# Gate parts and turned choice from one product per group, in a two-layer diffusion trunk with routed experts

### What does this kernel compute?

```python
def moe_ffn(h, w_router, b_router, w_gate, w_up, w_down, ws_gate, ws_up, ws_down):
    t = h.reshape(-1, shp[-1])
    s = jax.nn.sigmoid((t @ w_router).astype(jnp.float32))
    sel = s + b_router.astype(jnp.float32)
...
    _, eidx = lax.top_k(jnp.where(emask, sel, -jnp.inf), TOP_K)
    w_sel = jnp.take_along_axis(s, eidx, axis=1)
    w_sel = w_sel / jnp.sum(w_sel, axis=-1, keepdims=True) * ROUTED_SCALE
    gates = jnp.zeros((T, N_EXPERTS), jnp.float32).at[jnp.arange(T)[:, None], eidx].set(w_sel)
    hid = jax.nn.silu(jnp.einsum('td,edf->tef', t, w_gate)) * jnp.einsum('td,edf->tef', t, w_up)
    routed = jnp.einsum('tef,efd->td', hid * gates[:, :, None].astype(hid.dtype), w_down)
    shared = (jax.nn.silu(t @ ws_gate) * (t @ ws_up)) @ ws_down
    return (routed + shared).reshape(shp)
```

### Which lines change?

`scatter_prep` held four products for a visit: for each group a transpose of `pick` (128 columns, bf16, in PSUM columns 0 to 127), and for each group a product of `pick` with the 6 gate columns, both groups summed in PSUM columns 128 to 133. Afterwards it holds one product for each group, of `pick` with 134 columns: the 6 gate columns and, directly behind them, a 128x128 identity. Each group has its own 134 fp32 columns in PSUM. GpSimd writes the identity into all four `pick` buffers once in a layer, behind its clearing of buffers. VectorE copies `put` from fp32 columns and sums the gate parts over both groups and three parts (6 values in place of 3). TensorE's wait for GpSimd's clearing stands before the first preparation and no longer behind the shared expert. `pick` grows by 1 KB a partition; two routing buffers move into a region that is free at that time.

```diff
-    pick = sb("pick", [P, 2, NG, P + 8], bf16)
+    pick = sb("pick", [P, 2, NG, P + 6 + P], bf16)
...
-    selm = sb("sel_masked", [P, NG, N_EXP])
-    found = sb("found", [P, NG, N_EXP])
+    selm = sb("sel_masked", [P, NG, N_EXP], at=mb_at + 8192)
+    found = sb("found", [P, NG, N_EXP], at=mb_at + 8704)
...
-                nc.gpsimd.memset(slot_gate[:, :], 0.0).then_inc(cleared, 1)
+                nc.gpsimd.memset(slot_gate[:, :], 0.0)
+                pool.wait_ge(consts16, 3)
+                pool.wait_ge(kv_out, 64 * (l + 1))
+                nc.gpsimd.tensor_copy(pick[:, :, :, P + 6:].rearrange("p u g t -> p (u g) t"),
+                                      ident16[:, :].unsqueeze(1).to_broadcast([P, 2 * NG, P])).then_inc(cleared, 1)
...
                 def scatter_prep(u):
 
                     for g in range(NG):
-                        nc.tensor.transpose(PS[:, 4, 64 * g:64 * (g + 1)].bitcast(bf16), pick[:, u % 2, g, 0:P], ident16[:, :])
-                    for g in range(NG):
-                        last = mm(PS[:, 4, 128:134], pick[:, u % 2, g, 0:P], pick[:, u % 2, g, P:P + 6],
-                                  start=g == 0, stop=g == NG - 1, skip_group_check=True)
+                        last = mm(PS[:, 4, g * (P + 6):(g + 1) * (P + 6)], pick[:, u % 2, g, 0:P], pick[:, u % 2, g, P:P + 6 + P],
+                                  start=True, stop=True, skip_group_check=True)
                     last.then_inc(S["put_mm"], 1)
...
                 overflow_places()
+                pe.wait_ge(cleared, l + 1)
                 scatter_prep(0)
                 shared_down()
-                pe.wait_ge(cleared, l + 1)
                 for b in range(FIXED):
                     visit(0, b, FIXED_TILES)
...
                 def slots_of(u, bounds):
 
-                    v.tensor_copy(put[:, u % 2, :].rearrange("p (g t) -> p g t", g=NG),
-                                  PS[:, 4, 0:128].rearrange("p (g t) -> p g t", g=NG).bitcast(bf16))
+                    placed = PS[:, 4, 0:NG * (P + 6)].rearrange("p (g c) -> p g c", g=NG)
+                    v.tensor_copy(put[:, u % 2, :].rearrange("p (g t) -> p g t", g=NG), placed[:, :, 6:])
                     for e, rows_ in enumerate((slice(0, bounds), slice(bounds, P))):
                         last = v.tensor_reduce(slot_gate[rows_, u % 2:u % 2 + 1],
-                                               PS[rows_, 4, 128 + 3 * e:131 + 3 * e], AX.X, ALU.add)
+                                               placed[rows_, :, 3 * e:3 * e + 3], AX.XY, ALU.add)
                     last.then_inc(S["slots_done"], 1)
```

### What did one profiled run look like?

The page is one execution under the profiler, slowest core; times in us unless marked ns, Lnnn a source line. Parts: engine busy times, 40 slices in busy tenths (PEclk is TensorE's granted clock), DMA queues, the critical chain, the costliest instruction groups (busy, mean ns, idle before and its releaser), DMA issues.

```text
span 1412.0 us, 30289 instructions
## 1 busy us (share of the span) xinstructions
PE 1340.9 (95%) x12298; PEld 731.7 (52%) x12298; DVE 466.5 (33%) x1110; ACT 333.7 (24%) x594; POOL 64.9 (5%) x89
## 2 busy tenths in 40 slices
PE   4889989999999999999979997999999999999996
PEld 2667745444544544454448774545444544454453
DVE  0536481222222222222256457322222222222223
ACT  1425451111111111111153455111111111111111
POOL 0211010000000000000023002000000000000000
PEclk8899999999999999999999998999999999999999
DMA  9889468999999999999794944699999999999990
GB/s 368 306 339 376 157 253 360 396 410 405 407 399 404 410 400 412 412 391 406 294 339 172 366 172 180 273 397 402 411 391 413 403 398 420 400 398 417 396 407 32
DMA packets 86294, 497.42 MB, mean 352 GB/s; under 512 B 7728, under 2 KB 7728, under 8 KB 36336
## 3 DMA queue, kind: packets, MB, share of 16 engines
q1 hardware_dynamic: 84416, 491.58, 86.7%
q0 software_dynamic: 1840, 5.31, 1.0%
HBM read 494.24 MB, written 2.62 MB: 352 GB/s over the span
## 4 chain that ended last, share of the span: by engine, by line
PE 89%; DVE 3%; ACT 3%; DMA 3%; SPq 1%; issue 1%; POOL 1%; POOLq 0%; ACTq 0%
PE PS L880 31%; PE PS L911 16%; PE PS L855 13%; PE PS L682 11%; PE PS L872 9%; DMA weights<-in_w_in 3%; PE PS L823 2%; PE PS L899 1%; PE PS L703 1%; PE PS L844 1%; ACT weights_split L986 1%; SPq L390 1%; DVE h L1216 1%; PE PS L862 1%; ACT h L993 1%
## 5 line engine op out<-in xcount | busy, mean ns | idle before, releaser
L880 PE MATMUL PS<-weights,gathered 128*32 128x512 f32 (+1 forms) x3968 | 451.3, 592 | 0.0
L880 PEld LDWEIGHTS PS<-weights,gathered 128*32 128x32 f32 (+1 forms) x3968 | 133.6, 111 | 306.3 <-issue 306.3
L911 PE MATMUL PS<-weights,hiddenT 128*32 128x512 f32 (+1 forms) x1984 | 233.0, 595 | 0.0
L855 PEld LDWEIGHTS PS<-pick,x_parts 128*128 128x128 bf16 x3168 | 177.2, 98 | 54.7 <-issue 54.7
L855 PE MATMUL PS<-pick,x_parts 128*128 128x128 bf16 x3168 | 188.3, 219 | 0.0
L1542 DVE SCALAR_TENSOR_TENSOR hidden<-PS,slot_gate,silu 128x256 f32<-128x256 f32 x64 | 31.0, 484 | 397.8 <-ACT silu L1106 397.8
L1113 ACT ACTIVATE y_hi<-PS 128x512 fp32r<-128x512 f32 x128 | 76.4, 597 | 295.9 <-PE PS L911 295.9
L1552 DVE TENSOR_TENSOR y_lo<-PS,y_hi 128x512 fp32r<-128x512 f32 x128 | 88.5, 692 | 140.1 <-ACT y_hi L1113 140.1
L682 PE MATMUL PS<-weights_split,hT_high 128*128 128x512 f32 x448 | 114.5, 411 | 12.9 <-ACT hT_high L967 6.2
L1106 ACT ACTIVATE silu<-PS 128x256 f32<-128x256 f32 x64 | 24.5, 383 | 417.5 <-PE PS L880 417.5
L911 PEld LDWEIGHTS PS<-weights,hiddenT 128*32 128x32 f32 (+1 forms) x1984 | 60.5, 110 | 116.0 <-issue 114.6
(11 more groups left out here) (268 smaller groups left out, 942.3 us busy)
## 6 DMA issues: line engine op xcount, KB each, us to landing
weights<-in_w_gate SPq DMA_DIRECT2D x128, 1024.0 KB, 7.7
weights<-in_w_up SPq DMA_DIRECT2D x128, 1024.0 KB, 11.7
weights<-in_w_down SPq DMA_DIRECT2D x128, 1024.0 KB, 9.2
weights<-in_w_ada SPq DMA_DIRECT2D x24, 2048.0 KB, 13.6
weights<-in_w_in SPq DMA_DIRECT2D x9, 2048.0 KB, 17.6
weights<-in_w_out SPq DMA_DIRECT2D x4, 2048.0 KB, 9.8
weights<-in_w_in SPq DMA_DIRECT2D x2, 1024.0 KB, 24.4
weights<-in_ws_gate SPq DMA_DIRECT2D x2, 1024.0 KB, 5.4
```

The costliest lines, as they stand in the source:

```text
L855: last = mm(PS[:, 5 + half, j * P:(j + 1) * P], x3[:, g, part, jj, :], pick[:, u % 2, g, 0:P], start=(g, part) == (0, 0), stop=(g, part) = ...
L880: last = mm(PS[a:z, 4, :].rearrange("p (a n) -> p a n", a=2), xgT[:, b, j, a:z], w[:, e, :, j, :], start=j == 0, stop=j == KT - 1, tile_po ...
L911: last = mm(PS[a:z, bank, :], hidT[:, j, a:z], w[:, e, j, n * HALF:(n + 1) * HALF], start=j == 0, stop=j == FT - 1, tile_position=(0, a), ...
```

### What were the times without the change?

| | before |
|---|---|
| median of 3 runs | 1413.71 us (1413.25 to 1415.02) |
| the profiled execution | 1413.78 us, span 1412.0 us |
| PE busy | 1340.9 us (95%) |
| PEld busy (weight loads of TensorE) | 731.7 us (52%) |
| DVE busy | 466.5 us (33%) |
| ACT busy | 333.7 us (24%) |
| POOL busy | 64.9 us (5%) |
| chain that ended last, by engine | PE 89%, DVE 3%, ACT 3%, DMA 3% |
| loads of `w_gate`, `w_up`, `w_down`, issue to landing | 7.7, 11.7, 9.2 us |
| HBM over the span | 352 GB/s |
| first `scatter_prep` of the first layer starts | 211.14 us |

### What happened to the run time?

Change in run time: -0.18%.

| | before | after |
|---|---|---|
| median of 11 runs each | 1413.75 us (1412.32 to 1415.56) | 1410.82 us (1409.28 to 1413.43) |
| ratio | | 0.9982, 95% interval 0.9975 to 0.9990 |
| span of the profiled execution | 1412.0 us | 1407.5 us |

The change makes the kernel faster by 2.9 us, with an interval of 1.4 to 3.5 us (0.10% to 0.25%). The forecast was 7.2 us.

The account below looks back on a forecast made before the run. The prediction took TensorE to bound the loop over expert pairs; 0.10 to 0.13 us saved a visit, times 64, gave 6.4 to 8.3 us, say 7.2, hence 1406.5 us, between 1404.0 and 1411.5.

Parts of the forecast that it names:

- That TensorE bounds the loop: Loop over expert pairs: PE busy for all 320.00 us, so time spared TensorE per visit is spared the kernel, about 64 times.
- The price of a short product: Scatter's preparation: four bf16 products in 0.25 us, 62 ns each; the two 6-column ones cost as much as the 128-column transposes.
- The price of a long product: Changed preparation: 134 columns would take some 59 ns, by proportion from the gather's 56 ns for 128.
- The term for the two up to the down products: Changed preparation: two 134-column products plus about 0.03 us that the four hold above 56 ns make 0.12 to 0.15 us.
- The feared loss in the gather: Rows 524 bytes apart read 5 ns slower in 48 products: 0.24 us lost a visit, about 1422 us; slower by over 0.2%: 0.05.
- The added work is off the path: GpSimd copies the identity some 26 us before the first preparation; VectorE reads 256 fp32 values with most of a visit to spare.

### Why the forecast of 7.2 us was wrong, and where the saving went

The main cause: the two products of 6 columns that the change removes were worth 30 ns a visit together, not 124 ns. (A visit is the work for one pair of experts; there are 64. Its preparation is the group of products on `pick` ahead of the down products.) Most of what the forecast had spread over them is a gap of 90 to 95 ns between the preparation and the down products, which stays. With the two products alone left out of the kernel before, a visit took 15.490 us in place of 15.520 and the kernel 1412.0 us (ratio 0.9987, 0.9978 to 0.9997). The change, which removes them and widens the two others, brought the visit to 15.497 us: 23 ns * 64 visits = 1.5 us. The measured gain is 2.9 us, with an interval of 1.4 to 3.5 us that just holds it.

Point by point:

- **That TensorE bounds the loop** was right. It is busy for all of 320 us after the change as before, and a visit became 23 ns shorter where its preparation became 24 ns shorter (245 to 221).
- **The price of a short product** was the step that failed. The prediction took the 0.25 us from the first transpose to the first down product, divided it by four products, and got 62 ns each; it also took the start of the pair at half of that stretch as proof that they cost as much as the transposes. But the stretch holds a fifth thing. The starts are 66, 56 and 28 ns apart, and then come 95 ns before the down products begin, in each of the 64 visits. With 16 more short products in a row behind the changed preparation, each cost 25 ns, and the 95 ns stood unchanged behind the last.
- **What the 95 ns are.** They belong to the step from products on the full array to the down products, which work in strips of 32 columns. With the changed preparation moved ahead of the scatter (the fp32 products that add the visit before to the sums), the last scatter product was followed by 318 ns in place of 228: the gap stayed ahead of the down products. It does not depend on the type before it, bf16 or fp32, nor on how many products stand before it. Nor is it the four semaphore waits ahead of the down products: the gate and up products that follow them, in strips too, have four waits as well and start after 409 ns, as inside a group. And in the routing, where bf16 products without any wait go from the full array to 64 of its columns, 29 ns become 124. This agrees with the Trainium skill, "TensorEngine Tiling (Array Packing)", section "Key Properties": a change of the tiling mode, and not merely of the tile, drains the engine. That the time is a drain and not something else at that step is the page's word; the runs show its size, 90 to 95 ns beyond what the columns of the product before take, and its place.
- **Why even 2 * 28 ns weren't saved.** Ahead of that gap the last product counts with its columns: after one of 6 columns the down product starts 95 ns later, after one of 128 columns 149 ns later, after one of 134 columns 152 ns later. Behind the transposes the pair adds 56 + 28 = 84 ns up to the last start, and the last stretch falls from 149 to 95 ns, so it costs 30 ns. The same four products with the short pair in front took 265 ns in place of 245: there the pair costs 50 ns, against the 215 ns without it.
- **The price of a long product**, 59 ns for 134 columns, was right but for the 10 ns that the first of a group takes more: from the first to the second are 69 ns (66 for the first transpose before), and from the second to a product behind it 61 ns where short products followed it. The term for the two up to the down products was mis-sized all the same, by the mistake above: 0.12 to 0.15 us were forecast and 0.221 us measured, since only 0.03 us were put in where the gap of over 90 ns stands. For bf16 products the Trainium skill, "TensorE: Matmul & The Clock Gate", section "Wait — 56ns, not 53.3ns?", puts start to start at 128 columns near 56 ns and says that it never falls below about 25 ns however few the columns; the gather's 56 ns and the 25 ns of the 16 short products agree. By that rule the removed pair was worth about 50 ns, 3.2 us in 64 visits, an estimate from that page; the trace agrees where the pair stood in front (50 ns) and has 30 ns where it stood, ahead of the gap.
- **The feared loss in the gather** (the 48 products that fetch a visit's tokens), whose operand blocks of 128 columns moved from 272 to 524 bytes apart, did not come: 48 products take 2.70 us, against 2.69. Each product reads the adjacent columns of one block, so the distance does not lie inside a product.
- **The added work is off the path**, as forecast. GpSimd's copy of the identity takes 0.91 us and is done at 184.8 us, 25 us before the first preparation. VectorE's copy from fp32 takes 425 ns as that from bf16 did, and the DMA engines deliver 406 GB/s in the loop, 404 before.
- **What stays open**: 1.4 of the 2.9 us, which is within the interval. In the profiled pair 3 us of 4.5 lie outside the visits. TensorE's clock was granted at its lower level (1.2 GHz) for 54 us of the span after the change and 61 us before it, and for 52 to 62 us in all profiled kernels here, whatever they changed. Of the 3 us, 1.9 lie between the layers: from the down products of the first layer's last visit to those of the second layer's first, 199.4 us passed before and 197.5 after. The kernel before with the same four products in another order had 197.4 us there, with 56 us at the lower level, though its code outside the preparation is that of the kernel before; so a difference of this size comes about without the change. The other 1.2 us lie ahead of the first visit's down products (232.3 and 231.1 us), and whether the change has a part in them isn't known.

### What carries over to other kernels?

Never price an instruction by dividing a mixed stretch by its number of instructions: take start-to-start for each kind, and see what stands between the last one and the next kind. In merged rows it can be had from the span of the group less the duration of one (0.19 - 0.166 us for two short products here). Merging small products saved at most the small ones' spacing here, 25 to 28 ns each. When a group ends at a change from the full array to strips, put its shortest products last (245 against 265 ns here). And count those changes, which no merging removes: a visit has one each way. The one to strips costs some 90 ns; on the way back the first gather product starts 525 ns after the last gate and up product, 116 ns more than the 409 ns that are usual there.

### What did the runs show of the hardware?

- At the full granted clock (1.00): bf16 products with 6 columns, each with its own 128x128 weights, start every 25 ns (16 in a row); with 128 columns every 56 ns.
- From the full array to strips of 32 columns, the next start comes 95 ns after a 6-column bf16 product, 147 to 152 ns after one of 128 or 134, and 318 ns after a 512-column fp32r product where 228 is usual. From the full array to 64 of its columns, with no wait and bf16 on both sides, it comes after 124 ns where 29 is usual.
- From strips of 32 columns back to the full array: 525 ns to the next start, where 409 is usual between strips. Four semaphore waits that are already fulfilled, between strips and strips, add nothing to the 409 ns.
- Moving operands of 128 bf16 columns that begin 524 bytes apart are read as fast as at 272 bytes (56 ns each in both).
- VectorE's copy of 128x256 elements from PSUM takes 425 ns from fp32 and from bf16 alike.
